# Attention with the probabilities as stationary operand: token-major PV products in a hybrid encoder block

## What was changed

Three things are changed together in the attention stage.

*The PV product is turned round.* The probabilities are now the stationary operand, 128 keys x 128 queries at a time, and the values with one column of ones, 65 columns, the moving one. The result has queries on the partitions, 4 blocks of 128 queries x 66 columns in one bank. A turn is one head with 512 queries, a step takes two blocks of 128 keys, so a step has two score products of 512 columns as before, one exponential of 128 x 1024 as before, and eight PV products of 65 columns, each with its own weight load. There are 32 turns of 8 steps, which take bank 4 and bank 5 in turn. At a turn's end DVE takes the reciprocal of 128 x 4 sums and multiplies 128 x 256 values into `ot`; after two turns PE transposes the four 128 x 128 blocks of `ot`, and DVE copies them into `mixT`. POOL has no part in it.

*The GLA branch is laid out anew.* Forward tiles come every 12 steps from step 50. The two halves of `pe_U` and of `pe_scores` and the four groups of state products stand in successive steps. The square moves from ACT to DVE, after a copy of the PSUM bank into SBUF; the gate is multiplied first on POOL, and the scaling by the norm comes after it on DVE. The state update of a backward tile comes one step later.

*Buffers and loads.* `vo` shrinks from 24 KB to 17 KB a partition, two experts instead of three are loaded ahead of the output stage by SP, and ACT loads six there instead of five. The loop has 262 steps, not 273.

```diff
-        vo = A("vo", [128, NT, 4, 192], BF16)
+        vo = A("vo", [128, NT, 8, 66], BF16)
-        NEARLY = 3
+        NEARLY = 2
-        NIT = 16
+        NIT = 32
-        FW0 = 53
-        FW = lambda n, k: (n - k - FW0) // 13 if ...
-        NST = 273
+        FW0 = 50
+        FWP = 12
+        NST = 262
 # pe_att
-                    vw = vo[:, k, pair, par * 64:par * 64 + 128]
-                    for g in range(2):
-                        if k == 0 and it:
-                            e.wait_ge(s("v_o"), 2 * (it - 1) + g + 1)
-                        e.matmul(P[4 + g][:, :], lhsT=vw, rhs=pbuf[m % 4][:, g * 512:(g + 1) * 512], start=k == 0,
-                                 stop=k == 15).then_inc(s("p_pv"), 1)
+                    if j == 0 and it >= 2:
+                        if par:
+                            e.wait_ge(s("v_mx"), it // 2)
+                        else:
+                            e.wait_ge(s("v_o"), it - 1)
+                    for kt in range(2):
+                        k = 2 * j + kt
+                        for q in range(4):
+                            ins = e.matmul(P[4 + par][:, q * 66:q * 66 + 65], lhsT=pbuf[m % 4][:, kt * 512 + q * 128:kt * 512 + (q + 1) * 128],
+                                           rhs=vo[:, k, h, 0:65], start=k == 0 and q == 0, stop=k == 15 and q == 3)
+                    ins.then_inc(s("p_pv"), 1)
+                if n >= 20 and (n - 20) % 16 == 0:
+                    u = (n - 20) // 16
+                    e.wait_ge(s("v_o"), 2 * u + 2)
+                    for q in range(4):
+                        ins = e.transpose(out=Pb[5][:, q * 128:(q + 1) * 128], in_=ot[u % 2][:, q, :], identity=ident[:, :])
 # dve_att, at the end of a turn
-                            e.tensor_copy(out=osb[u % 2][g][:, :], in_=P[4 + g][:, :]).then_inc(s("v_o"), 1)
...
-                        e.reciprocal(out=rcb[g][:, :], in_=rcb[g][:, :]).then_inc(s("v_rc"), 1)
+                    e.reciprocal(out=rc[par][:, :], in_=pv[:, :, 64]).then_inc(s("v_rc"), 1)
+                    e.tensor_tensor(out=ot[u % 2][:, :, par * 64:(par + 1) * 64], in0=pv[:, :, 0:64], in1=bcast_ap(rc[par][:, 0:1], [[1, 4], [0, 64]]),
+                                    op=ALU.mult).then_inc(s("v_o"), 1)
+                    e.tensor_copy(out=mixT[:, 4 + pair, qb * 512:(qb + 1) * 512], in_=Pb[5][:, 0:512]).then_inc(s("v_mx"), 1)
 # dve_gla
+            f = FW(n, 14)
+                e.tensor_copy(out=on[:, :, :], in_=P[6][:, :].rearrange("p (h n) -> p h n", h=4)).then_inc(s("v_on"), 1)
+                e.tensor_tensor(out=sqo[:, :]..., in0=on[:, :, :], in1=on[:, :, :], op=ALU.mult).then_inc(s("v_sqo"), 1)
+            f = FW(n, 6 + FWP)
+                e.tensor_tensor(out=ogt[:, :]..., in0=onS[:, :, :], in1=bcast_ap(sso[:, 4:5], [[1, 4], [0, 128]]),
+                                op=ALU.mult).then_inc(s("v_og"), 1)
 # act_gla
-                e.activation(out=sqo[:, :], in_=P[6][:, :], func=AF.Square).then_inc(s("a_sqo"), 1)
 # pool_att
-                        e.tensor_tensor(out=mixT[:, 4 + pair, qsl], in0=osb[u % 2][g][:, :], in1=rcb[g][:, :], op=ALU.mult).then_inc(s("g_mix"), 1)
```

More of the change, by code:

```diff
@@ L888, in pe_og, with pe_og_intra @@
-        def pe_og(e, t):
+            rows = slice(par * 64, (par + 1) * 64)
+            if par:
+                e.wait_ge(s("p_sc"), 4 * t + 2 * d_ + 1)
+            for hp in range(2):
+                h = hp * 2 + par
+                ins = e.matmul(P[bank][:, h * 128:(h + 1) * 128], lhsT=kr[rows, d_ * 2 + hp, tsl], rhs=qr[rows, d_ * 2 + hp, tsl],
+                               start=True, stop=True)
+            ins.then_inc(s("p_sc"), 1)
+        def pe_og_intra(e, t):
             for h in range(4):
@@ L972, in pe_att @@
-            for n in range(NST):
-                if n < 256 and not (n >= 18 and n % 16 == 3):
-                    scores(n)
-                if n >= 18 and n % 16 == 2 and n + 1 < 256:
-                    scores(n + 1)
+            for n in range(NST):
+                if n < 256:
+                    it, j = divmod(n, 8)
+                    pair, qb, par, h = att_it(it)
+                    if n >= 2:
+                        e.wait_ge(s("a_p"), n - 1)
+                    for kt in range(2):
+                        k = 2 * j + kt
+                        ins = e.matmul(PA[n % 2][:, kt * 512:(kt + 1) * 512], lhsT=khT[0:96, h, k * 128:(k + 1) * 128],
+                                       rhs=qhT[0:96, h, qb * 512:(qb + 1) * 512], start=True, stop=True)
+                    ins.then_inc(s("p_s"), 1)
@@ L1016, in dve_gla @@
         def dve_gla(e, n):
+            b = BW(n, 4)
+            if b is not None:
+                e.wait_ge(s("p_U"), 2 * (b + 1))
+                dve_state(e, 1, 15 - b, b)
             b = BW(n, 1)
```

245 lines of the change are left out of this document (110 added, 135 removed).

## What the kernel has to compute

```
h   = rms_norm(x);  proj = h @ w_in              # split into gated and attention parts
# gated linear attention (GLA), 4 heads, keys 64, values 128, chunks of 64 tokens, both directions
S_c = diag(exp(g_c)) S_(c-1) + k_c^T v_c         # state from chunk to chunk
o   = (mask * (q_rel k_rel^T)) v + q exp(b) S    # within the chunk + from the state, forward + backward
gla = rms_norm(o) * silu(gate)
# latent attention (MLA), 8 heads, 96-wide queries and keys, 64-wide values, no mask
p   = softmax(q k^T * 96**-0.5);  mla = p v
x   = x + concat(gla, mla) @ w_out
h   = rms_norm(x)
x   = x + sum over 2 chosen of 32 experts of gate * (silu(h wg) * (h wu)) wd
```

## The kernel as it stood

| | us |
|---|---|
| median of the runs | 1189.68 |
| lowest, highest of three | 1181.9, 1193.96 |
| profiled execution: span of the slowest core, first to last instruction | 1185.9 |
| spans of the eight cores | 1158.6 to 1185.9 |
| PE busy, share of the span | 773.9 (65%) |
| PE weight loads | 411.9 (35%) |
| DVE | 479.7 (40%) |
| ACT | 554.3 (47%) |
| POOL | 399.9 (34%) |

### Profiler output for the unedited kernel

One profiled execution on the slowest core, in us unless ns is written; L12 is line 12 of the kernel. 1 busy time (PEld: TensorE's weight loads), 2 busy tenths in 40 slices (PEclk: granted clock), 3 DMA queues, 4 the chain that ended last, 5 costly groups with the idle time before them and its releaser, 6 DMA issues.

```text
span 1185.9 us, 18053 instructions; the slowest of 8 cores (1158.6 to 1185.9 us)
## 1 busy us (share of the span) xinstructions
PE 773.9 (65%) x5084; PEld 411.9 (35%) x5170; DVE 479.7 (40%) x948; ACT 554.3 (47%) x935; POOL 399.9 (34%) x560
## 2 busy tenths in 40 slices
PE   0566762187789788888888866685028456664571
PEld 0244442022234333333333322343026335453451
DVE  1476773066504545653653562366232111111120
ACT  1477773055547687876786751353014122231230
POOL 2245544023207634423423311004524333242441
PEclk9989996578799999999998897997559787987885
DMA  8479766445415576679998127997128999999976
GB/s 159 117 128 157 145 100 106 74 72 105 73 22 90 90 107 100 99 135 139 112 126 110 20 112 206 354 280 219 28 64 223 256 253 261 239 261 253 252 143 108
DMA packets 58312, 174.84 MB, mean 147 GB/s; under 512 B 11413, under 2 KB 11925, under 8 KB 57685
## 3 DMA queue, kind: packets, MB, share of 16 engines
q0 software_dynamic: 27680, 90.89, 47.7%
q1 hardware_dynamic: 27657, 74.93, 21.4%
q10 hardware_dynamic: 2880, 7.87, 2.1%
HBM read 198.47 MB, written 85.71 MB: 240 GB/s over the span
## 4 chain that ended last, share of the span: by engine, by line
PE 33%; DMA 25%; DVE 15%; issue 13%; ACT 5%; another core or an unknown queue 2%; POOL 2%; SPq 1%; DVEq 1%; ACTq 0%; POOLq 0%
DMA out<-yq,LQ 8%; PE pb L968 8%; PE pb L987 7%; DMA hs<-h_rows,LT 7%; PE pb L1531 3%; DMA zb<-gk_b 3%; DMA X<-x 3%; DMA gcol<-g_col 2%; PE pb L698 2%; DVE rcb L1098 2%; ACT pbuf L1013 1%; PE pb L830 1%; PE pb L678 1%; PE pb L884 1%
## 5 line engine op out<-in xcount | busy, mean ns | idle before, releaser
L1013 ACT ACTIVATE pbuf<-pb 128x1024 bf16<-128x1024 f32 x256 | 251.9, 1024 | 87.8 <-PE pb L968 86.4
L968 PE MATMUL pb<-qhT,khT 96*128 96x512 bf16 x512 | 157.9, 392 | 9.6 <-ACT pbuf L1013 9.3
L987 PE MATMUL pb<-pbuf,vo 128*128 128x512 bf16 x478 | 150.5, 392 | 10.4 <-DVE rcb L1086 8.2
L1580 ACT ACTIVATE xT<-pb 128x1024 bf16<-128x1024 bf16 x32 | 32.8, 1024 | 194.6 <-PE pb L1508 149.3
L1448 POOL DMA_INDIRECT out<-yb,LT x32 | 50.9, 1590 | 163.5 <-DVE yb L1625 90.7
L314 POOL DMA_DIRECT2D w_bf<-w_exp x96 | 52.1, 544 | 156.2 <-PE pb L968 148.9
L1531 PE MATMUL pb<-xT,wsl 128*128 128x160 bf16 x1024 | 95.9, 256 | 0.0
L1531 PEld LDWEIGHTS pb<-xT,wsl 128*128 128x128 bf16 x1024 | 87.9, 110 | 9.0 <-issue 2.7
L987 PEld LDWEIGHTS pb<-pbuf,vo 128*128 128x128 bf16 x512 | 50.7, 100 | 74.1 <-issue 20.6
L1625 DVE TENSOR_SCALAR yb<-pb,LT 128x512 f32<-128x512 f32 x32 | 24.0, 751 | 124.6 <-PE pb L1542 122.5
L1210 POOL DMA_INDIRECT lists<-ent,posA x32 | 31.8, 993 | 111.5 <-DVE posA L1416 102.3
(11 more groups left out here) (270 smaller groups left out, 1500.8 us busy)
## 6 DMA issues: line engine op xcount, KB each, us to landing
w_bf<-w_exp POOLq DMA_DIRECT2D x96, 512.0 KB, 7.1
wsl<-w_bf SPq DMA_DIRECT2D x108, 384.0 KB
xt<-x SPq DMA_DIRECT2D x16, 512.0 KB, 6.0
X<-x SPq DMA_DIRECT2D x16, 512.0 KB, 8.2
out<-X SPq DMA_DIRECT2D x16, 512.0 KB, 7.4
wsl<-w_bf ACTq DMA_DIRECT2D x20, 384.0 KB
h_rows<-hb SPq DMA_DIRECT2D x16, 256.0 KB, 6.1
wo<-w_out POOLq DMA_DIRECT2D x1, 2048.0 KB
```

The source lines that it names most:

```text
L968: ins = e.matmul(PA[n % 2][:, g * 512:(g + 1) * 512], lhsT=khT[0:96, h, k * 128:(k + 1) * 128], rhs=qhT[0:96, h, qsl], start=True, stop=True)
L987: e.matmul(P[4 + g][:, :], lhsT=vw, rhs=pbuf[m % 4][:, g * 512:(g + 1) * 512], start=k == 0, stop=k == 15).then_inc(s("p_pv"), 1)
L1013: e.activation(out=pbuf[n % 4][:, :], in_=PA[n % 2][:, :], func=AF.Exp, scale=scale).then_inc(s("a_p"), 1)
L1580: e.activation(out=xT[:, i % 8, :, 0:MAIN], in_=Pb[tr_no(i) % 2][:, :].rearrange("p (c n) -> p c n", c=8), func=AF.Copy).then_inc(s("a_xT" ...
```

## On the chip

Run time went down by 3.9%.

The changed kernel takes 1141.05 us in the median of four runs (1134.16 to 1142.38), beside 1191.82 for the kernel before on the same chip: a ratio of 0.961, 95% interval 0.957 to 0.965. It is faster by 3.9%, 46 to 51 us, where 81 were forecast; 1141 lies in the range, 33 us above the predicted 1108. The program has a second, slower state: all ratios and intervals here leave such runs out, the medians of the single experiments do not, and the profiles of `e2_attonly` and `e5_shift` fell into it.

The account below looks back on a forecast made before the run. PE was taken to set the attention stage's pace. An earlier DVE start (-85.6 us) and added expert loads (+4.5) gave -81 us, from the median 1189.68 to 1108 us; range 1088 to 1146.

Parts of the forecast that it names:

- Part 1: PV products in the attention stage: eight load-and-product pairs of 65 columns at 28 ns each, 0.22 us a step.
- Rival C: Weight loads bind PE: 81 ns a pair, step 1.09 us plus 0.2 for the gated branch, 1165 us; chance 0.05.
- Part 2: Accumulator banks: their stalls and 52.4 us of DVE reciprocals go; four new transposes cost PE 0.22 us every 16 steps.
- Part 3: Gated branch on PE: split products take 0.11 to 0.22 us a step and fit in PE's free 0.30 us.
- Part 4: Gated branch on DVE and POOL: 0.05 us a step for waits and lower clock, making forward steps 1.04 us.
- Part 6: Attention stage's weight conversion ends last, at 629 us, at 110 to 118 GB/s; DVE starts at 645, gaining 85.6 us.
- Part 5: Attention stage's end: 2.5 us of division, transposes and copy in place of some 14; compute ends at 624 us.
- rival A: Conversion keeps up at 126 GB/s, compute ends the stage at 624, 1104 us; chance 0.66 together with the forecast.
- Part 7: Output stage: six experts' loads fall into it instead of five, adding 4.5 us.
- Rival B: DVE's chain or a pair price of 56 ns stretches the step to 1.12 to 1.25 us, 1123 to 1156 us; chance 0.20.
- Rival D: PE runs at the lower clock, 1.2 GHz, 1.75 us a step in the attention stage, 1280 us; chance 0.04.

Follow-up runs that it names:

- e2_attonly: The changed kernel's attention part alone, with the gated branch in the order of the kernel before; 1149.37 us, ratio 0.957.
- e5_shift: The changed kernel with 16 of 56 conversions moved to the gate stage, the rest every sixth step, masks and output gain loaded there; 1141.24 us, ratio 0.952.

## Afterwards

### Why the forecast was right and where it was wrong

- *Part 1, PV pairs at 28 ns: right, within 2 ns.* Eight take 0.24 us, 30 ns each, where transposes follow. Rival C, 81 ns a pair by the Trainium skill's "TensorE: Matmul & The Clock Gate", section "Back-to-back issue gap", did not come: these pairs have 65 columns, and even with no fetch late the whole step is 1.05 us, under the 1.09 that it asked for without the gated pieces. Longer runs of pairs stood in the trace of the kernel before: in the experts' stage 16 pairs of 160 columns, a load for each, follow each other 69 ns apart, and so they do in the changed kernel.
- *Part 2, banks: right.* The list of PE's waits shows none for the division.
- *Part 3, the split pieces fit in 0.30 us: nearly.* A step with a piece takes 0.99 to 1.00 us at full clock (0.45 + 0.33 + 0.22, where 0.44 + 0.22 and 0.11 to 0.22 were forecast), so PE bounds it and not ACT at 0.96; 0.03 a step. That the split pays at all was not measured: the attention part alone gives the same time.
- *Part 4, 0.05 us a step for waits and for lower clock: this is the step that failed.* Measured is 1.193 against 1.04. Without conversions it is 1.05, so the charge for semaphore waits was about right. What was missing is a link between parts 6 and 4: the forecast had the DMA engines full, and had the conversion only end late, with no engine waiting for it inside the stage. PE's instruction packets go through the same DMA engines. On core 2, from the table's readings: full-clock steps of over 1.6 us hold some 15 us beyond 1.0 each, 43 us at the lower clock (1.73 a step there) for some 17, and the rest of the 39 is shared between steps partly in either.
- *Part 5, the end of the stage: right.* DVE's last copy of the stage ends at 665.27, 2.5 us behind the last exponential, as forecast. The whole way to DVE's first X is 25.0 us, forecast 24.5, but by other terms (part 6): that it fits is luck.
- *Part 6, the conversion ends last: wrong in order, right in rate.* The rate was 110 to 116 GB/s at a share of about 1.0. But compute was slower than forecast, and the sync engine's queue shows that nothing of the conversion was waited for:

```profile
654.11 8.67 ACT L1030 ACTIVATE pbuf<-pb 128x1024 bf16<-128x1024 f32 x9
```

```profile
663.46 5.22 SPq L1176 DMA_DIRECT2D wsl<-w_bf  x8
671.82 4.45 SPq L1185 DMA_DIRECT2D ent<-c_ent  x1
```

```profile
664.85 0.42 DVE L1112 COPY hT<-pb 128x512 bf16<-128x512 bf16 x1 [0.64 <-PE pb L1010]
687.75 2.48 DVE L1321 TENSOR_TENSOR X<-X,pb 128x512 f32<-128x512 f32 x4 [22.48 <-DMA ent<-c_ent]
```

The last exponential ends at 662.78 and wsl's loads are issued at 663.46, which is rival A's sign. ent then takes 15.9 us to land (DVE starts at 687.75), not the 8 of the forecast, and so the tail came out the same by other terms.
- *Part 7: missed by 7.5 us.* The rest of the program became 3.0 us shorter, not 4.5 longer. No run tests it.
- *Rival B* gave 1123 to 1156 and the time lies there, but by another way: neither the pair price nor DVE's chain stretched the step. *Rival D* named the lower clock; it held 14% of the stage on core 2 and, as the runs show, behind the stands and not by the light step alone.

### What to carry to other kernels

A change that multiplies an engine's instructions (here eight short products for two long ones) has to be paid for in instruction supply too: look at the "instruction" packets, how often they come, and what share of the DMA engines' time other transfers take at that moment. A wait that reads "issue" in the middle of a burst that needs no semaphore is the sign. Then move or cheapen the transfers (the conversions here held the engines twice as long per byte written as plain copies on another queue) before splitting work more finely; the kernel before had no such loss that could be measured, so a background load that was free under the old code need not be under the new.

### What was not expected of the hardware

- PE's instructions come in blocks of 16384 B, one for each 252 to 256 of its recorded instructions and about one each 10 us at this density. With conversions at a DMA share near 1 the largest gap of PE behind a block is 0.8 to 1.0 us in the mean and up to 3; without them 0.34.
- Every one of the 76 stands of the kernel with fewer conversions had a DMA share of 0.93 or more in the 4 us before it, and none of 13 blocks that came while the load of `w_out` filled the engines in the kernel without conversions was late.
- The kernel before, with 17 blocks in 343 us in place of 29 in 302, loses nothing measurable to the same conversions (0.999, 0.995 to 1.003). That its blocks simply last twice as long is argued, not shown.
- A conversion from 4-byte to 2-byte values on GpSimd's queue holds a DMA engine 514 ns for each 4096 B written, a plain copy on the sync engine's queue 232 ns.
- On core 2 of the changed kernel the slow stretches inside the stage last 7 to 17 us, each behind a stand of 1.8 to 2.3 us, while stands of 1.1 to 1.6 us left the clock as it was; on other cores some stands of 1.5 and 1.6 us did not. With half the PV pairs the stretch at the stage's start lasted up to 79 us.
